# Routing by pairs of heads, moved modulation tiles and new step costs in a two-layer attention and expert-gather kernel

## Chip, cores and metric

One core of a Trainium2 chip. The metric is the device time of one execution in microseconds. All data are float32.

## What is computed

Two layers over 384 tokens, which stand as three blocks of 128: one context block and two latent blocks. A layer is two residual halves, each with a layer norm and a modulation (shift, scale, gate) that comes from a conditioning vector:

```python
x = layer_norm(ALPHA * x + g1 * token_mix(x * (1 + sc1) + sh1), ...)
x = layer_norm(ALPHA * x + g2 * peer_ffn(x * (1 + sc2) + sh2), ...)
...
q = (xt @ w_q).reshape(n, PEER_HEADS, 2, PEER_QHALF)            # 8 heads, two halves
s = jnp.einsum('nhpc,hpkc->nhpk', q, sub_keys)                  # 128 scores per half
top_s, top_i = lax.top_k(s, PEER_TOPK)                          # 16 best of each half
cand_s = top_s[:, :, 0, :, None] + top_s[:, :, 1, None, :]      # 256 sums per head
best_s, best_j = lax.top_k(cand_s.reshape(n, PEER_HEADS, -1), PEER_TOPK)
experts = jnp.take_along_axis(cand_i, best_j, axis=-1)          # 16 experts per head
gates = jax.nn.softmax(best_s, axis=-1)
a = jnp.einsum('tkd,td->tk', u_tab[e_blk], x_blk)
w = g_blk * jax.nn.gelu(a)
out = jnp.einsum('tk,tkd->td', w, v_tab[e_blk])
```

So each token has 8 x 16 = 128 experts, and each expert has one row u and one row v of 1024 numbers. `token_mix` is attention of three kinds and a Fourier mixing between an input projection (7 tiles of 256 columns) and an output projection (4 tiles).

## The kernel before

Six blocks stand in a row: 0 (context), 1 and 2 (latent) of layer 0, then 3, 4, 5 of layer 1. A mix is the attention half of one context block (mixes 0 and 2) or of both latent blocks together (mixes 1 and 3). All engines walk through one list, `SCHEDULE`, in the same order, and each does its own share of a step; they meet through semaphores that count.

**The gather.** For each of a block's 128 slots (one expert for every one of 128 tokens) GpSimd issues one indirect DMA (L589) that brings u and v, 8 KB for each partition, into a ring of 8 places (`uv_rows`). DVE takes the dot product of u with the token (L1206), ACT makes gelu, weight and a diagonal matrix (L885, L889, L893), and PE adds diagonal times v into `acc` (L701, four matmul records for a slot), which frees the place. A turn, `("gather", q, h, h + 1)`, is two slots; PE sums those of turn h - 2 in turn h (`BEHIND`), so a block has 64 turns and two more for the last sums. GpSimd waits for `route_ready` of the whole block before its first slot.

**Beside the gather.** `beside(q, steps, behind)` spreads other steps over the turns of block q in proportion to `COST`, and leaves the last `behind` turns without such steps. Beside block 0 run mix 1 and its queries, beside block 1 the routing of block 2 and the input projection of mix 2, beside block 2 the rest of mix 2, beside block 3 mix 3, beside block 4 the routing of block 5, beside block 5 nothing. "wq" steps make query and scores of a head (L816, L825), "top" takes the sixteen best of four lists (two heads), and "pick" the sixteen best sums of two heads. "pick" 4 and 5 then end the routing of all 8 heads at once: three operations over 2048 elements for either half of the index (L1167, L1169, L1170), one exponential on ACT (L1009), and the gates (L1179). At a block's end come "gate2" (L1190, L794) and in the next block "ln2", which reads `acc`; PE may not touch `acc` for the next block before that.

**Weights.** Every weight tile is 1 MB, issued by SyncE (L516) in the list's order into 3 places of `wtiles`. Until the gather starts, the ring's memory serves as 16 places more; `EARLY_TILES` counts the tiles that may use it, and the first gather waits until they are used. "mod" steps, one w_mod tile each (L721, L731), make the modulation: 5 steps (4 tiles) for each of six parts (shift, scale, gate of either half) of each layer. Those of shift 1 and scale 1 of layer 0 come first; the others are filled in between later steps by `FILL`, and what is left stands beside block 1.

In the list before, 64 tiles are early; steps `("mod", 1, 5, 1)` to `("mod", 1, 5, 4)` are left, with three tiles. All of block 0's routing, with 17 "mod" steps among its last "top" and "pick" steps, and the transposes of mix 1 ("xT") and its first projection stand ahead of the first turn.

Of the kernel before, what the change touches and what calls it, by code (L numbers as in the profile page):

```python
# [31 lines left out]
U32 = mybir.dt.uint32  # L32
# [5 lines left out]
P = 128  # L38
# [12 lines left out]
PER_TOKEN = R_H * TOPK  # L51
ALPHA = (2 * DEPTH) ** 0.25
# [71 lines left out]
def query_steps(m):  # L124
# [149 lines left out]
ROUTE = numbered(("pick",), lambda s: [s[1]] if s[2] == 5 else [])  # L274
# [36 lines left out]
EARLY_TILES = sum(s in TILES for s in SCHEDULE[:SCHEDULE.index(("xT", BLOCKS[1][0]))])  # L311
# [35 lines left out]
def hybrid_step(nc, i, o):  # L347

    ctx = ExitStack()
    with ctx:  # L350
# [662 lines left out]
        def _(dve):  # L1013
# [127 lines left out]
            def pick_experts(q, part):  # L1141
# [29 lines left out]
                if part < 5:  # L1171
                    return
# [183 lines left out]
```

## Time and profile before

| | |
|---|---|
| median of 3 runs | 2594.09 us (2585.73 to 2606.0) |
| profiled execution | 2596.99 us, span 2595.2 us |
| busy PE / DVE / ACT / POOL | 2175.1 / 1471.3 / 839.9 / 855.1 us |
| moved by DMA | 962.04 MB, mean 371 GB/s |
| gather (queue q0) | 805.36 MB |
| other loads and stores (q1) | 152.06 MB |

The time of an execution is the span from its first to its last instruction and 1.8 us around it. Busy PE counts matmuls, whose ends are modelled, so it reads a little high where PE waits between them. A block below begins and ends with the last sum of a block (708.7, 1060.6, 1446.2, 1920.9, 2254.9 us for blocks 0 to 4).

### The profile page before, as it was taken

What the parts mean: (1) busy time and instruction counts of PE and PEld (TensorE: products, weight loads), DVE (VectorE), ACT (ScalarE), POOL (GpSimd) and SP (SyncE); (2) the same over time, 40 slices, a digit from 0 to 9 for tenths busy, and PEclk for the clock granted to TensorE, in tenths of its full rate; (3) what the DMA queues carried; (4) which work ended last, traced back from release to release, by engine and by line L of the source; (5) the groups of instructions that cost most, each with busy time, mean ns of one, the idle gap of its engine ahead of it and who ended that gap; (6) DMA issues with size and microseconds to landing.
All of it is one profiled execution on the core that took longest, in us unless ns stands there. A gap on an engine that the chain in (4) does not pass through costs nothing.

```text
span 2595.2 us, 22854 instructions
## 1 busy us (share of the span) xinstructions
PE 2175.1 (84%) x7370; PEld 1179.5 (45%) x7370; DVE 1471.3 (57%) x3171; ACT 839.9 (32%) x2632; POOL 855.1 (33%) x772
## 2 busy tenths in 40 slices
PE   7997999899687888798887799999968786777775
PEld 5585655566232344354443465567523332323222
DVE  0146456456788544545668446644786767544444
ACT  2423366232222232443222237622222222222222
POOL 0001235222244443233444124422324444343331
PEclk8797999999798999899998899999979898999998
DMA  9958989799799999999999699979979999999996
GB/s 397 369 202 357 334 341 412 294 388 373 285 387 421 395 421 421 374 373 418 419 420 392 255 348 369 415 283 362 361 272 416 422 420 395 378 423 421 421 422 252
DMA packets 142631, 962.04 MB, mean 371 GB/s; under 512 B 15920, under 2 KB 24240, under 8 KB 28208
## 3 DMA queue, kind: packets, MB, share of 16 engines
q0 software_dynamic: 110592, 805.36, 76.7%
q1 hardware_dynamic: 30912, 152.06, 15.3%
q10 hardware_dynamic: 1008, 3.17, 0.3%
q8 instruction: 58, 0.95, 0.1%
q14 instruction: 61, 0.50, 0.0%
HBM read 958.17 MB, written 2.36 MB: 370 GB/s over the span
## 4 chain that ended last, share of the span: by engine, by line
PE 49%; DMA 26%; DVE 15%; issue 5%; ACT 3%; POOL 0%; SPq 0%; DVEq 0%; POOLq 0%; ACTq 0%
PE acc L701 27%; DMA uv_rows<-in_peer_uv,experts 25%; PE pair L757 8%; PE pair L816 6%; DVE products L1206 3%; PE pair L721 2%; PE pair L794 1%; PE pair L642 1%; DVE arena L1132 1%; PE pair L620 1%; DMA uv_rows<-in_w_mod 1%; ACT weight L889 1%; PE pair L731 1%; DVE arena L1167 1%; DVE arena L1169 1%
## 5 line engine op out<-in xcount | busy, mean ns | idle before, releaser
L701 PE MATMUL acc<-uv_rows,diag 128*128 128x512 f32 x3072 | 1474.6, 632 | 274.5 <-ACT diag L893 274.3
L589 POOL DMA_INDIRECT uv_rows<-in_peer_uv,experts x768 | 854.9, 1113 | 1702.2 <-PE acc L701 1372.2
L1206 DVE CUSTOM_DVE_ANT_0 products<-uv_rows,h_tok 128x1024 bf16<-128x1024 f32 x768 | 940.9, 1225 | 741.4 <-DMA uv_rows<-in_peer_uv,experts 730.5
L701 PEld LDWEIGHTS acc<-uv_rows,diag 128*128 128x128 f32 x3072 | 602.1, 202 | 1088.0 <-issue 677.0
L885 ACT ACTIVATE gelu<-dots 128x2 f32<-128x2 f32 x384 | 78.3, 204 | 1220.7 <-DVE dots L1206 1220.3
L893 ACT ACTIVATE diag<-consts,weight 128x128 f32<-128x128 f32 x768 | 260.2, 386 | 0.0
L757 PE MATMUL pair<-wtiles,hT 128*128 128x256 f32 x976 | 220.7, 385 | 13.3 <-ACT hT L849 13.3
L757 PEld LDWEIGHTS pair<-wtiles,hT 128*128 128x128 f32 x976 | 188.7, 194 | 52.9 <-issue 28.0
L889 ACT ACTIVATE weight<-gelu,gates 128x1 f32<-128x1 f32 x768 | 184.3, 287 | 12.6
L835 ACT COPY arena<-pair 128x256 f32<-128x256 f32 (+3 forms) x154 | 83.4, 549 | 281.0 <-PE pair L757 109.6
L816 PE MATMUL pair<-hT,wtiles 128*128 128x256 f32 (+1 forms) x864 | 154.2, 337 | 0.0
L816 PEld LDWEIGHTS pair<-hT,wtiles 128*128 128x128 f32 x864 | 137.9, 191 | 22.9 <-issue 10.5
L794 PE MATMUL pair<-arena,consts 128*128 128x512 f32 x40 | 34.1, 1004 | 51.5 <-DVE arena L1190 51.5
L885 ACT ACT_TABLE_LOAD x51 | 65.4, 1283 | 0.9
L1206 DVE DVE_READ_ACCUMULATOR2_ANT dots<- 128x1 f32 x768 | 63.1, 82 | 0.0
L721 PE MATMUL pair<-uv_rows,cond_s 128*32 128x256 f32 x576 | 53.8, 513 | 4.5 <-DMA uv_rows<-in_w_mod 2.1
L1031 DVE TENSOR_REDUCE maxes<-pair 128x2 f32<-128x768 f32 (+1 forms) x36 | 28.1, 780 | 50.6 <-PE pair L620 50.2
L864 ACT ACT_TABLE_LOAD x31 | 39.8, 1283 | 36.1 <-DVE neg_max L1032 36.0
L731 PEld LDWEIGHTS pair<-consts,mod_row 128*128 128x128 f32 x192 | 34.1, 256 | 35.8 <-issue 15.2
L1126 DVE MAX8 top_s<-arena 128x8 f32<-128x128 f32 x96 | 20.9, 280 | 49.1 <-ACT arena L835 49.0
L731 PE MATMUL pair<-consts,mod_row 128*128 128x2 f32 x192 | 37.1, 303 | 13.0 <-ACT mod_row L835 12.9
L1088 DVE TENSOR_REDUCE root_in<-arena 128x10 f32<-128x640 f32 x6 | 4.9, 820 | 72.7 <-ACT arena L946 72.7
(113 smaller groups left out, 1192.5 us busy)
## 6 DMA issues: line engine op xcount, KB each, us to landing
uv_rows<-in_w_mod SPq DMA_DIRECT2D x36, 1024.0 KB, 14.2
wtiles<-in_peer_wq SPq DMA_DIRECT2D x27, 1024.0 KB, 5.7
wtiles<-in_w_in SPq DMA_DIRECT2D x24, 1024.0 KB, 9.6
wtiles<-in_w_out SPq DMA_DIRECT2D x15, 1024.0 KB, 6.9
wtiles<-in_w_mod SPq DMA_DIRECT2D x12, 1024.0 KB, 12.3
uv_rows<-in_peer_uv,experts POOLq DMA_INDIRECT x768, 11.0
rows<-in_ln_g SPq DMA_DIRECT2D x12, 512.0 KB, 7.9
rows<-in_ln_b SPq DMA_DIRECT2D x12, 512.0 KB, 11.1
```

Source lines behind the costliest of these rows:

```text
L589: pool.indirect_dma_start(out=uv_rows[:, slot, :, :].rearrange("p t d -> p (t d)"), out_offset=None, in_=i["peer_uv"], in_offset=bass.Indi ...
L701: last = nc.tensor.matmul(acc[:, half, :], diag[:, slot, :], uv_rows[:, slot, 1, half * 512:(half + 1) * 512], start=False, stop=True, ski ...
L721: last = nc.tensor.matmul(dst[at:at + QUADRANT, 0, 0:TW], cond_s[:, k, :], w[:, k, :], start=(k < GROUPS_OF_PE), stop=(k >= NC - GROUPS_OF ...
L731: last = nc.tensor.matmul(dst[:, 0, 2 * k:2 * k + 2], mod_row[:, (t - 1) % 2, k * P:(k + 1) * P], const("halves"), start=True, stop=True)
L757: last = nc.tensor.matmul(dst, hT[:, k, b * P:(b + 1) * P], w[:, k, :], start=(k == 0), stop=(k == NC - 1))
L794: last = nc.tensor.matmul(dst[:, n, :], ones, z[:, n * 512:(n + 1) * 512], start=True, stop=True)
L816: last = nc.tensor.matmul(dst[:, h, 0:t], w[:, k, h * P:(h + 1) * P], hT[:, k, 0:t], start=(k == 0), stop=(k == NC - 1))
L835: last = nc.scalar.copy(out, src)
L885: nc.scalar.activation(gelu[:, slot:slot + G], dots[:, slot:slot + G], ACT.Gelu).then_inc(gelu_ready, 1)
L889: nc.scalar.activation(weight[:, slot + j:slot + j + 1], gelu[:, slot + j:slot + j + 1], ACT.Copy, scale=gates[:, q % 3, at:at + 1]).then_ ...
L893: nc.scalar.activation(diag[:, slot + j, :], ident, ACT.Copy, scale=weight[:, slot + j:slot + j + 1]).then_inc(diag_ready, 1)
L1206: nc.vector.tensor_tensor_reduce(out=products[:, :], in0=uv_rows[:, slot, 0, :], in1=h_tok[:, slot_q, :], scale=1.0, scalar=0.0, op0=ALU.m ...
```

## The change

"pick" of two heads now does all of the routing of these two: sums, sixteen best, index arithmetic for both halves in one pass over 1024 elements, exponential, gates. It exists four times for a block, not six, and each ends with its own `route_ready`; GpSimd waits for one at each 32nd slot. `FILL` has no "top" and "pick". Only block 0's first two heads are routed ahead of the first turn, the other six beside block 0, ahead of mix 1. 43 tiles are early. The 21 "mod" steps that are left go to two places: `("mod", 1, 1, 4)`, which has no tile, beside block 1, and 20 steps with 16 tiles beside block 2, between its attention and its output projection. `COST` has new numbers, and `behind` is 6, 1, 6, 6, 6 for blocks 0 to 4 instead of 2, 0, 3, 2, 3. Where some steps stand by this, in turns of the block beside which they run:

| step | before | after |
|---|---|---|
| `("pick", 0, 1)`, `("pick", 0, 2)`, `("pick", 0, 3)` | ahead of the turns | after 1, 5, 8 |
| `("proj", 1, 3)`, first of mix 1 | ahead of the turns | after 10 |
| attention steps of mix 1, first to last | after 9 to 33 | after 19 to 33 |
| `("wq", 1, 8)`, last scores of mix 1 | after 58 | after 57 |
| last "pick" of block 1 | after 62 | after 58 |
| attention steps of mix 2 | after 3 to 12 | after 3 to 9 |
| 20 "mod" steps of layer 1 | ahead of the turns and block 1 | after 11 to 25 of block 2 |
| `("outp", 2, 0)` | after 15 | after 26 |
| `("wq", 2, 8)` / last "pick" of block 3 | after 51 / 59 | after 55 / 57 |
| attention steps of mix 3 | after 12 to 35 | after 14 to 30 |
| `("wq", 3, 8)` / last "pick" of block 4 | after 59 / 62 | after 56 / 58 |
| last "pick" of block 5 | after 53 | after 50 |

The diff's core follows. It also brings code by which DVE could add some of the rows of v itself; it is for the blocks of a list that is empty, so that no instruction comes of it, and it is left out here.

```diff
+PARTS = 4
+PER_PART = PER_TOKEN // PARTS
+PART_H = R_H // PARTS
...
-    return steps + [("pick", q, 4), ("pick", q, 5)]
+    return steps
...
-    return [s for n in range(4) for s in (("top", q, n), ("pick", q, n))] + [("pick", q, 4), ("pick", q, 5)]
+    return [s for n in range(PARTS) for s in (("top", q, n), ("pick", q, n))]
...
-COST = {"mod": (3, 3), "bias": (2, 2), "xT": (3, 3), "proj": (4, 6), "norm": (4, 6), "qkT": (2, 2), "att": (3, 12),
-        "four": (0, 0), "kvout": (0, 0), "oT": (1, 1), "gate": (3, 3), "gate2": (0, 0), "outp": (4, 7),
-        "ln1": (3, 3), "h2": (4, 4), "wq": (4, 8), "top": (4, 4), "pick": (5, 5), "ln2": (4, 4)}
+COST = {"mod": (3, 3), "bias": (2, 2), "xT": (3, 3), "proj": (4, 7), "norm": (6, 6), "qkT": (3, 3), "att": (3, 8),
+        "four": (1, 2), "kvout": (0, 0), "oT": (2, 2), "gate": (3, 3), "gate2": (0, 0), "outp": (4, 7),
+        "ln1": (4, 4), "h2": (3, 3), "wq": (5, 8), "top": (5, 5), "pick": (9, 9), "ln2": (4, 4)}
...
-    return COST[step[0]][by_mix and len(BLOCKS[step[1]]) - 1] + 3 * (step[0] == "pick" and step[2] >= 4)
+    return COST[step[0]][by_mix and len(BLOCKS[step[1]]) - 1]
...
-FILL = {"kvout": 1, "qkT": 1, "att": 2, "four": 1, "ln1": 3, "h2": 1, "top": 2, "pick": 5}
+FILL = {"kvout": 1, "qkT": 1, "att": 2, "four": 1, "ln1": 3, "h2": 1}
...
-    last = queries.index(("wq", 0, R_H))
-    s += filled_in(mix_end(0), fill, FILL) + queries[:last + 1] + filled_in(queries[last + 1:], fill, FILL)
-    s += beside(0, mix_start(1) + mix_middle(1) + mix_end(1) + query_steps(1), 2)
-
-    s += beside(1, route_steps(2) + fill + mix_start(2))
-    s += beside(2, mix_middle(2) + mix_end(2) + query_steps(2), 3)
-    s += beside(3, mix_start(3) + mix_middle(3) + mix_end(3) + query_steps(3), 2)
-    s += beside(4, route_steps(5), 3)
+    first = queries.index(("pick", 0, 0)) + 1
+    s += filled_in(mix_end(0), fill, FILL) + queries[:first]
+    s += beside(0, queries[first:] + mix_start(1) + mix_middle(1) + mix_end(1) + query_steps(1), 6)
+
+    before_mix, after = [t for t in fill if t[2] < PART_G1 or t[1] == 0], [t for t in fill if t[1] and t[2] >= PART_G1]
+    s += beside(1, route_steps(2) + before_mix + mix_start(2), 1)
+    s += beside(2, mix_middle(2) + after + mix_end(2) + query_steps(2), 6)
+    s += beside(3, mix_start(3) + mix_middle(3) + mix_end(3) + query_steps(3), 6)
+    s += beside(4, route_steps(5), 6)
...
-EARLY_TILES = sum(s in TILES for s in SCHEDULE[:SCHEDULE.index(("xT", BLOCKS[1][0]))])
+EARLY_TILES = sum(s in TILES for s in SCHEDULE[:SCHEDULE.index(("wq", 0, 0))])
...
-        cand = arena[:, 4096:6144]
+        cand = arena[:, 4096:4096 + PART_H * TOPK * TOPK]
+        hit = arena[:, 4608:4608 + 2 * PART_H * TOPK * TOPK]
...
-                pool.wait_ge(route_ready, ROUTE[q])
                 if q == 0:
                     pool.wait_ge(w_used, EARLY_TILES)
                 for k in range(PER_TOKEN):
...
+                    if k % PER_PART == 0:
+                        pool.wait_ge(route_ready, PICK[(q, k // PER_PART)])
...
-                elif kind == "pick" and a[1] == 4:
-                    act.wait_ge(best_ready, ROUTE[a[0]])
+                elif kind == "pick":
+                    act.wait_ge(best_ready, PICK[a])
                     nc.scalar.activation(gate_e[:, :, :], gate_e[:, :, :], ACT.Exp).then_inc(gate_exp, 1)
...
+                link(nc.vector.tensor_tensor(c4, spread(top4[:, :, 0, :].unsqueeze(3), shape),
+                                             spread(top4[:, :, 1, :].unsqueeze(2), shape), ALU.add))
+                flat = cand.rearrange("p (h n) -> p h n", h=PART_H)
+                top_sixteen([(flat[:, h], best_s[:, PART_H * part + h], best_j[:, PART_H * part + h]) for h in range(PART_H)])
+                nc.vector.tensor_tensor(gate_e[:, :, :], best_s[:, heads, :], spread(best_s[:, heads, 0:1], [P, PART_H, TOPK]),
+                                        ALU.subtract).then_inc(best_ready, 1)
+                nc.vector.tensor_copy(top_f[:, :, :], top_i[:, lists, :])
+                nc.vector.tensor_scalar(half_j[:, :, 0, :], best_j[:, heads, :], 4, None, ALU.logical_shift_right)
+                link(nc.vector.tensor_scalar(half_j[:, :, 1, :], best_j[:, heads, :], 15, None, ALU.bitwise_and))
+                link(nc.vector.tensor_copy(half_f[:, :], half_j[:, :, :, :].rearrange("p h f k -> p (h f k)")))
+                by_slot = hit.rearrange("p (n a) -> p n a", a=TOPK)
+                link(nc.vector.tensor_tensor(by_slot, spread(half_f[:, :].unsqueeze(2), [P, 2 * PER_PART, TOPK]),
+                                             spread(iota.unsqueeze(1), [P, 2 * PER_PART, TOPK]), ALU.is_equal))
+                by_list = hit.rearrange("p (n k a) -> p n k a", k=TOPK, a=TOPK)
+                link(nc.vector.tensor_tensor(by_list, by_list, spread(top_f[:, :, :].unsqueeze(2), [P, 2 * PART_H, TOPK, TOPK]),
+                                             ALU.mult))
+                link(nc.vector.reduce_sum(picked[:, :, :, :].rearrange("p h f k -> p (h f k)"), by_slot, AX.X))
+                link(nc.vector.scalar_tensor_tensor(out=picked[:, :, 0, :], in0=picked[:, :, 0, :], scalar=float(KEYS),
+                                                    in1=picked[:, :, 1, :], op0=ALU.mult, op1=ALU.add))
...
+                link(nc.vector.tensor_scalar(experts[:, slot, at].rearrange(by_head, h=PART_H), picked[:, :, 0, :],
+                                             float(l * EXPERTS), None, ALU.add))
+                dve.wait_ge(gate_exp, PICK[(q, part)])
+                link(nc.vector.reduce_sum(gate_n[:, :], gate_e[:, :, :], AX.X))
+                link(nc.vector.reciprocal(gate_n[:, :], gate_n[:, :]))
+                nc.vector.tensor_tensor(gates[:, slot, at].rearrange(by_head, h=PART_H), gate_e[:, :, :],
+                                        spread(gate_n[:, :].unsqueeze(2), [P, PART_H, TOPK]), ALU.mult).then_inc(route_ready, 1)
+                dve.wait_ge(route_ready, PICK[(q, part)])
```

## Rows read from the trace of the kernel before

**Rows 1.** Windows, a block each: us, engines' busy us, granted clock, DMA share, GB/s.
```profile
233.60:708.70 475.10, 435.11 (x1575) 271.35 (x1573) 267.33 (x574) 188.72 (x502) 153.28 (x135) 0.95 0.89 348
708.70:1060.60 351.90, 284.81 (x704) 129.48 (x704) 225.48 (x488) 97.74 (x357) 145.98 (x128) 0.92 1.00 409
1060.60:1446.20 385.60, 321.27 (x987) 165.25 (x987) 236.31 (x515) 125.41 (x406) 148.95 (x128) 0.91 0.98 395
1446.20:1920.90 474.70, 433.00 (x1579) 270.39 (x1578) 272.47 (x580) 187.34 (x498) 143.65 (x128) 0.95 0.86 331
1920.90:2254.90 334.00, 257.19 (x521) 104.61 (x520) 222.06 (x480) 87.67 (x327) 145.02 (x128) 0.91 0.99 407
```
**Rows 2.** Windows, inside block 5, where only the gather runs.
```profile
2400.00:2420.00 20.00, 14.92 (x33) 5.75 (x32) 9.87 (x16) 5.07 (x20) 7.50 (x8) 1.00 1.01 422
```
**Rows 3.** DMA issues by line: count, size, median us to landing.
```profile
wtiles<-in_w_mod SPq DMA_DIRECT2D x12, 1024.0 KB, 12.3
```
**Rows 4.** Windows: first projection to last scores, then the tails; blocks 0 and 3.
```profile
240.60:646.80 406.20, 393.00 (x1486) 252.84 (x1487) 223.11 (x481) 168.49 (x445) 130.83 (x114) 0.98 0.92 360
1466.20:1866.40 400.20, 389.98 (x1490) 252.13 (x1491) 213.07 (x463) 164.38 (x434) 126.02 (x112) 0.98 0.89 343
646.80:708.70 61.90, 39.94 (x77) 16.54 (x75) 43.38 (x93) 14.53 (x41) 17.01 (x17) 0.78 0.71 280
1866.40:1920.90 54.50, 33.73 (x62) 13.72 (x60) 42.14 (x91) 13.36 (x36) 14.62 (x14) 0.75 0.67 268
```
**Rows 5.** Timeline of PE in the query steps beside block 0: start, us, what.
```profile
606.27 7.07 PE L816 MATMUL pair<-hT,wtiles 128*128 128x256 f32 x32
...
614.06 7.03 PE L701 MATMUL acc<-uv_rows,diag 128*128 128x512 f32 x16
620.93 7.07 PE L816 MATMUL pair<-hT,wtiles 128*128 128x256 f32 x32
```
**Rows 6.** Windows, the opening while block 0 is routed.
```profile
184.00:220.00 36.00, 25.29 (x245) 18.83 (x248) 34.73 (x149) 9.91 (x34) 0.00 (x0) 0.83 1.00 409
```
**Rows 7.** Timeline of the opening: start, us, engine, what, idle before and releaser.
```profile
172.50 0.87 DVE L1126 MAX8 top_s<-arena 128x8 f32<-128x128 f32 x4 [23.85 <-ACT arena L835]
...
177.85 0.69 DVE L1151 TENSOR_TENSOR arena<-top_s 128x512 f32<-128x512 f32 x1
...
182.92 0.88 DVE L1126 MAX8 top_s<-arena 128x8 f32<-128x128 f32 x4
...
214.16 0.29 DVE L1156 TENSOR_TENSOR gate_e<-best_s 128x128 f32<-128x128 f32 x1
...
230.83 0.29 DVE L1179 TENSOR_TENSOR gates<-gate_e,gate_n 128x128 f32<-128x128 f32 x1
...
233.64 1.07 POOL L589 DMA_INDIRECT uv_rows<-in_peer_uv,experts  x1 [233.19 <-PE pair L721]
234.62 5.70 ACT L849 ACTIVATE hT<-pair,mod_cols 128x128 f32<-128x128 f32 x16 [1.50 <-PE pair L610]
...
239.76 1.22 DVE L1206 CUSTOM_DVE_ANT_0 products<-uv_rows,h_tok 128x1024 bf16<-128x1024 f32 x1 [8.65 <-DMA uv_rows<-in_peer_uv,experts]
...
240.58 0.77 PE L757 MATMUL pair<-wtiles,hT 128*128 128x256 f32 x1 [4.83 <-ACT hT L849]
```
**Rows 8.** Timeline at the end of block 0.
```profile
690.97 1.80 POOL L589 DMA_INDIRECT uv_rows<-in_peer_uv,experts  x1 [26.37 <-DVE gates L1179]
...
693.27 1.22 DVE L1206 CUSTOM_DVE_ANT_0 products<-uv_rows,h_tok 128x1024 bf16<-128x1024 f32 x1
...
694.54 1.22 DVE L1206 CUSTOM_DVE_ANT_0 products<-uv_rows,h_tok 128x1024 bf16<-128x1024 f32 x1
```
**Rows 9.** Group of the index sums on DVE: busy us, mean ns, idle before.
```profile
L1167 DVE TENSOR_TENSOR arena<-half_f,consts 128x2048 f32<-128x2048 f32 x12 | 27.5, 2293 | 0.4
```
**Rows 10.** Timeline of ACT around the exponential of one routing.
```profile
674.59 0.31 ACT L1009 ACTIVATE gate_e<-gate_e 128x128 f32<-128x128 f32 x1
674.92 1.28 ACT L885 ACT_TABLE_LOAD   x1
```

More of the change, by code:

```diff
@@ L273 @@
 UNIT = numbered(("att",), lambda s: [unit for unit in units_of(s[1], s[2])[2:] if unit])
-ROUTE = numbered(("pick",), lambda s: [s[1]] if s[2] == 5 else [])
+PICK = numbered(("pick",), lambda s: [s[1:]])
 GATE = numbered(("gate", "gate2"), lambda s: [(BLOCKS[s[1]][0], 1) if s[0] == "gate" else (s[1], 2)])
@@ L285, in routes_before, with summed_by_dve, summed_before @@
 def routes_before(step):
-    return sum(s[0] == "pick" and s[2] == 5 for s in SCHEDULE[:SCHEDULE.index(step)])
+    return sum(s[0] == "pick" for s in SCHEDULE[:SCHEDULE.index(step)])
+SHARED_WITH_DVE = ()
+def summed_by_dve(n):
+    return n // PER_TOKEN in SHARED_WITH_DVE and n % 4 == 3
+def summed_before(n):
+    by_dve = sum(summed_by_dve(k) for k in range(n))
+    return n - by_dve, by_dve
 def mix_of(q):
@@ L470, in hybrid_step @@
         row_used = sem("row_used")
+        row_added = sem("row_added")
         gelu_ready = sem("gelu_ready")
@@ L586, in _ @@
                     slot = n % RING
+                    if k % PER_PART == 0:
+                        pool.wait_ge(route_ready, PICK[(q, k // PER_PART)])
                     if n >= RING:
-                        pool.wait_ge(row_used, n - RING + 1)
+                        by_pe, by_dve = summed_before(n - RING + 1)
+                        if summed_by_dve(n - RING):
+                            pool.wait_ge(row_added, by_dve)
+                        else:
+                            pool.wait_ge(row_used, by_pe)
                     pool.indirect_dma_start(
@@ L891, in expert_weights @@
                     for j in range(G):
+                        if summed_by_dve(first + j):
+                            continue
                         act.wait_ge(weight_ready, first + j + 1)
@@ L1142, in pick_experts @@
                 l, slot = q // 3, q % 3
-                c4 = cand.rearrange("p (h a b) -> p h a b", h=R_H, a=TOPK)
-                top4 = top_s[:, :, :].rearrange("p (h f) k -> p h f k", f=2)
-                shape = [P, R_H, TOPK, TOPK]
-                top_f = scores[:, place_in_mix(q), 0:2 * R_H * TOPK].rearrange("p (h f k) -> p h f k", f=2, k=TOPK)
-                if part < 4:
-                    heads = slice(2 * part, 2 * part + 2)
-                    two = [P, 2, TOPK, TOPK]
-                    link(nc.vector.tensor_tensor(c4[:, heads], spread(top4[:, heads, 0, :].unsqueeze(3), two),
-                                                 spread(top4[:, heads, 1, :].unsqueeze(2), two), ALU.add))
-                    flat = cand.rearrange("p (h n) -> p h n", h=R_H)
-                    top_sixteen([(flat[:, h], best_s[:, h], best_j[:, h]) for h in (2 * part, 2 * part + 1)])
@@ L1171, in pick_experts @@
-                if part < 5:
-                    return
-                link(nc.vector.scalar_tensor_tensor(out=picked[:, 0, :], in0=picked[:, 0, :], scalar=float(KEYS),
-                                                    in1=picked[:, 1, :], op0=ALU.mult, op1=ALU.add))
-                link(nc.vector.tensor_scalar(experts[:, slot, :], picked[:, 0, :], float(l * EXPERTS), None, ALU.add))
-                dve.wait_ge(gate_exp, ROUTE[q])
+                heads = slice(PART_H * part, PART_H * (part + 1))
@@ L1177, in pick_experts @@
+                at = slice(part * PER_PART, (part + 1) * PER_PART)
+                by_head = "p (h k) -> p h k"
+                link(nc.vector.tensor_scalar(experts[:, slot, at].rearrange(by_head, h=PART_H), picked[:, :, 0, :],
+                                             float(l * EXPERTS), None, ALU.add))
+                dve.wait_ge(gate_exp, PICK[(q, part)])
                 link(nc.vector.reduce_sum(gate_n[:, :], gate_e[:, :, :], AX.X))
                 link(nc.vector.reciprocal(gate_n[:, :], gate_n[:, :]))
-                nc.vector.tensor_tensor(gates[:, slot, :].rearrange("p (h k) -> p h k", h=R_H), gate_e[:, :, :],
-                                        spread(gate_n[:, :].unsqueeze(2), [P, R_H, TOPK]), ALU.mult).then_inc(route_ready, 1)
@@ L1197, in expert_dots, with add_rows @@
                     wait_drained(dve, ("H2", q))
-                for h in range(h0, min(h1, GROUPS)):
-                    for j in range(G):
+                def add_rows(h):
+                    for n in range(q * PER_TOKEN + h * G, q * PER_TOKEN + (h + 1) * G):
+                        if not summed_by_dve(n):
+                            continue
+                        slot, before = n % RING, summed_before(n)[1]
+                        dve.wait_ge(weight_ready, n + 1)
+                        if before:
+                            dve.wait_ge(row_added, before)
+                        if before == summed_before(q * PER_TOKEN)[1]:
+                            nc.vector.tensor_scalar(dve_sum[:, :], uv_rows[:, slot, 1, :], weight[:, slot:slot + 1], None,
+                                                    ALU.mult).then_inc(row_added, 1)
+                        else:
+                            nc.vector.scalar_tensor_tensor(out=dve_sum[:, :], in0=uv_rows[:, slot, 1, :],
+                                                           scalar=weight[:, slot:slot + 1], in1=dve_sum[:, :],
+                                                           op0=ALU.mult, op1=ALU.add).then_inc(row_added, 1)
+                for h in range(h0, h1):
+                    for j in range(G if h < GROUPS else 0):
                         n = q * PER_TOKEN + h * G + j
```

51 lines of the change are left out of this document (26 added, 25 removed).

## The prediction

> **What bounds the kernel now.** I cut the span at the end of each block's last sum and read each piece's engines and DMA rate [rows 1]. There are two regimes. Blocks 1, 2, 4 and 5 are DMA bound: in the last block alone the 16 engines move 422 GB/s at a share of 1.01 [rows 2], and block 1 averages 409, block 2 395, block 4 407. One slot is one row pair of 8 KB for each of 128 partitions, 1.049 MB, so a slot costs 1.049 MB / 0.422 = 2.49 us, and so does a weight tile, 1024 KB [rows 3]. Blocks 0 and 3 move only 348 and 331 GB/s. There PE is the limit: between the first projection and the last score round of the mix that runs beside the block it is busy 393 of 406.2 us and 390 of 400.2 us [rows 4]. So early rows help there only where PE has something to do with them. In the weight stage of those blocks a query step takes PE 614.06 - 606.27 = 7.8 us and two turns (of two slots each) 620.93 - 614.06 = 6.87, so a turn 3.44 us [rows 5]. A turn costs DMA 4.98 us, so beside nothing else DMA is late, beside a query step PE is.
>
> Only two places in these blocks leave PE idle: the tails after the last score round, 61.9 us in block 0 and 54.5 us in block 3, with 39.9 and 33.7 us of busy PE [rows 4]. There the gather's queue sits 26.4 us until the gates of the next block are written [rows 8]. That is what the change aims at. The opening is a third place: from 184 to 220 us DVE is busy 34.7 of 36.0 us with routing, and DMA moves 409 GB/s meanwhile [rows 6]; what it moves are the modulation tiles that stand between routing steps.
>
> **Part 1, the opening and block 0.** Before, the first gather leaves at 233.64 us, when the last early tile is used, and the first projection of mix 1 starts at 240.58 [rows 7]. After, it may leave when pair 0 of block 0 is routed. "top" takes 177.85 - 172.50 = 5.35 us [rows 7]; the sort half of a "pick" of two heads is what a "pick" is now, 182.92 - 177.85 = 5.07 us to the next "top" [rows 7]. The old ending ran once for 128 slots, 214.16 to 231.1, 17 us [rows 7]. The new one works on 1024 elements three times: between 0.69 us for 512 [rows 7] and 2.293 us for 2048 [rows 9] lies 1.22 us, 3.7 us in all; ten small operations at about 0.2 us make 2.0 us. So a pick is 10.7 us, and a block's routing 4 x (5.35 + 10.7) = 64 us on DVE against 59 us. Pair 0 is free at 177.85 + 10.7 = 188.5, the first dot follows 6.1 us later (233.64 to 239.76, rows 7), at 195. From there DVE does, in the order written, three tops (16 us), three picks (32 us), sixteen dots at 1.27 us, the distance of two of them [rows 8] (20 us) and waits some 2 us for the second slot: 265, then two more dots (2.5 us). ACT's modulation of both blocks, 5.7 us [rows 7], stands behind the weights of that turn on ACT (some 2 us), so the first projection starts near 276, 35.4 us later than now. By then PE has summed eight turns that it now sums later, and one turn less lies ahead of the last score round: 9 x 3.44 = 31.0 us taken off the PE-bound stretch. So the lead of 45 us in the first gather is spent: DVE was the limit of the opening, and PE does less useful work in it than before.
>
> In the PE-bound stretch a top and a pick stand in one turn: DVE is away from the dots for 16 us while PE has three turns and a query step queued, 3 x 3.44 + 7.8 = 18.1 us; the dots, ACT and the sum then come some 2 us late. Three such places: +6 us (0 to +15). ACT waits in each pick for the sort, but it has drained what PE needs next.
>
> The tail: from the last score round DVE has some 2 us of dots, then top and pick 16 us, then six turns, of which the ring holds four. The last four slots are released only as those are summed, near +23, and land at one per 2.49 us until +38; from the last dot's start, now at 694.54 [rows 8], to the end of the block at 708.7 are 14.2 us. So the tail is +53 instead of 61.9: -8.9 us (-22, all of PE's idle, to 0). Block 0 together: 35.4 - 31.0 + 6 - 8.9 = +1.5 us (-22 to +17).
>
> **Part 2, the tiles that move.** Three modulation tiles leave block 1: 3 x 2.49 = -7.5 us, as it is DMA bound. Sixteen come into block 2: 16 x 2.49 = +39.8 us. Block 2 moved 395 of 422 GB/s, so 385.6 x (1 - 395/422) = 25 us of idle DMA could take some of them: the term lies between +15 and +52 (the upper end adds one landing of 12.3 us [rows 3] that PE waits for). I take +39.8, because three tile slots are no more than now, and are filled ahead in either kernel. These tiles were free before: they landed while DVE routed [rows 6].
>
> Block 2's attention steps get single turns, seven for ten; if all of the block's 25 us idle lay there now, three tenths more would be 8 us: +4 us (0 to 8). The extra 5 us of DVE and the longer pauses of a pick in a DMA-bound block are covered by the ring: eight slots are 19.9 us of DMA, a pick is 10.7 us. Where the cover is thin, each of four picks costs up to what it is longer than half an old ending, 10.7 - 8.5 = 2.2 us: +4 us (0 to 9).
>
> **Part 3, block 3.** No opening here. The last score round comes three turns earlier (53 sums ahead of it, not 56): -10.3 us; stalls of picks +3 us. In the tail DVE reaches the last top at +6.7 (it still has three turns of dots, 7.6 us, as the pick before it ran long), ends the pick at +25, has the ring's eight slots until +36, the last four at +46, and 14.2 us more: 60.5 instead of 54.5, +6.0 us. Together -1.3 us (-21 to +15): the pick's idle is replaced by six turns of rows at DMA speed, behind the same DVE chain.
>
> **Part 4, the hand-overs 0 to 1 and 3 to 4.** Gathers are no longer held 26 us. But a full ring of eight is all that can land until the accumulator is read. Its 19.9 us of DMA start now at 690.97, 17.7 us before block 0 ends [rows 1, 8]; so 2.2 us is gained, -2 us each (26.4 - 19.9 = 6.5 at most, 0 at least). Block 4: longer picks, +2 us (0 to 9).
>
> Extra table loads: a pick needs exp between gelus. In the trace the load behind the exp starts at 674.92, when the exp of 0.31 us from 674.59 ends [rows 10]: 2 x 1.28 us, and nothing between. The Trainium skill, "ScalarE: Activation LUTs", section "What ACT_TABLE_LOAD costs", adds a drain of about 1.38 us to each switch, which speaks against 24 exps in place of 6; if it fell on PE in six picks of the PE-bound blocks it would be an estimated 6 x 2.8 = 17 us more. The trace does not show such a gap here, and the sum goes without it.
>
> **Sum.** +1.5 - 7.5 + 39.8 + 4 + 4 - 1.3 - 4 + 2 = +38.5 us. The profiled execution took 2597 us, 3 us over the median of 2594, so 2594 + 38 = **2632 us**.
>
> **Rivals.** *The tails close* (not slower): if the six turns kept PE fed from the last score round on, the idle of both tails, 22 + 21 us [rows 4], goes, in place of my -8.9 and +6.0: 2632 - 40 = 2592, no change. For it: the wait of 26 us at the gates is plainly gone. Against: the last pick still stands between the last scores and the last rows, and each row needs DVE. It decides if DVE reaches the last top within 2 us and finds its rows landed. *Tails close and tiles hide*: block 2's idle 25 us takes tiles as well: 2592 - 25 = 2567. For it: 395 GB/s; against: the same three tile slots. *DVE becomes the limit in the query stage*: top and pick together are away 16 us eight times in blocks 0 and 3; if PE lost 6 us at each, not 1 to 2, 8 x 5 = 40 us more: 2672. Against: DVE is busy only 223 of 406 us there [rows 4]. *The change does not release early*: no; the wait stands before each 32nd slot.
>
> **How the numbers follow.** My forecast 0.55, spread over 2605 to 2660 by its terms; tails close 0.22 (2575 to 2610); with tiles hidden 0.13 (2545 to 2575); DVE limit 0.10 (2660 to 2690). A range of 2566 to 2664 leaves out about 0.1 at each end. What a measurement of this kernel can tell from no change is about 1%, 26 us. Faster by that 0.14, within it 0.32 (tails close, and the low tenth of my forecast), slower 0.54.
>
> **What the changed profile would show.** First gather near 189 us and first projection of mix 1 near 276; no wait of the gather's queue on the gates at the ends of blocks 0 and 3; block 0 ending near 710, block 1 about 10 us shorter, block 2 some 45 us longer at 400 GB/s or more, block 3 within 15 us of 475. I am wrong if the first projection comes before 260, if the tails shrink below 45 us, or if block 2 grows by less than 25 us.

## The result, and the profile after

The changed kernel takes 2674.03 us (median of 4 runs, 2656.25 to 2688.5) against 2591.22 us: a ratio of 1.0307, interval 1.023 to 1.0384. It is 83 us slower; the forecast was 38 us slower, 2632 us, with a range of 2566 to 2664. The profiled execution took 2688.5 us.

The windows of the blocks in the changed kernel, cut at the last sum of each block as in [rows 1]. Columns: window, us, busy us of PE, PEld, DVE, ACT, POOL, granted clock, DMA share, GB/s.

```profile
193.60:720.40 526.80, 450.61 (x1686) 286.45 (x1686) 318.60 (x795) 204.59 (x526) 147.84 (x135) 0.92 0.85 322
720.40:1079.00 358.60, 282.56 (x644) 129.62 (x644) 230.46 (x523) 104.35 (x357) 141.63 (x128) 0.89 0.97 393
1079.00:1518.20 439.20, 351.33 (x1308) 183.08 (x1307) 241.48 (x550) 143.80 (x463) 139.44 (x128) 0.89 0.95 385
1518.20:1993.90 475.70, 433.06 (x1578) 270.75 (x1578) 277.05 (x615) 194.85 (x507) 144.35 (x128) 0.95 0.86 330
1993.90:2344.50 350.60, 260.26 (x521) 105.51 (x520) 227.03 (x515) 95.97 (x336) 139.50 (x128) 0.88 0.95 388
```

Blocks 1 and 4 are the surprise. Block 1 has three tiles less to fetch and is longer; block 4 fetches what it fetched before and is 16.5 us longer; both fell from a DMA rate of 409 and 407 GB/s to 393 and 388. Block 3 did not change.

The opening took different times in the profiled executions, before the change has any effect, as these windows of 60 to 100 us show. First the changed kernel, then a later one of this study (e7):

```profile
60.00:100.00 40.00, 37.80 (x259) 24.62 (x258) 3.46 (x13) 14.73 (x52) 0.00 (x0) 0.69 0.95 390
```
```profile
60.00:100.00 40.00, 36.44 (x360) 24.32 (x358) 5.57 (x21) 19.91 (x75) 0.00 (x0) 0.96 1.02 421
```

At a granted clock of 0.69 PE gets 259 matmul records done, at 0.96 it gets 360. In the profiled executions of this study the first "top" starts at 156.5 to 161.7 us where this window was granted 0.87 or more, and at 168.4 to 176.7 where it was granted 0.68 or 0.69 (172.5 in the kernel before [rows 7], 176.7 in the changed one). The edits are not the reason: the kernel before and e11 have the same opening, with the first "top" at 172.5 and 160.3 us. Why the clock differs stays open. So below block 0 is timed from its first "top". That takes most of this luck out of the comparison of blocks. Us from last sum to last sum, one profiled execution each:

| kernel | block 0 | 1 | 2 | 3 | 4 | 5 |
|---|---|---|---|---|---|---|
| before | 536.2 | 351.9 | 385.7 | 474.7 | 334.0 | 329.0 |
| changed | 543.6 | 358.7 | 439.2 | 475.8 | 350.5 | 331.0 |
| e1, sort and ending apart | 529.9 | 342.6 | 433.3 | 470.5 | 331.6 | 329.8 |
| e2, opening of before | 560.7 | 371.5 | 396.6 | 474.9 | 347.8 | 328.2 |
| e4, e1 and e2 | 552.7 | 352.2 | 375.7 | 471.3 | 331.1 | 328.0 |
| e5, top and pick together | 543.4 | 382.7 | 464.2 | 483.9 | 366.4 | 329.7 |
| e6, PE kept busy | 541.0 | 355.0 | 446.5 | 478.2 | 340.3 | 329.0 |
| e7, the best kernel | 533.6 | 354.1 | 375.7 | 470.6 | 331.6 | 330.7 |
| e9, e7, whole release | 532.1 | 352.0 | 375.7 | 470.9 | 332.0 | 330.0 |
| e10, e7, early start | 530.1 | 344.5 | 431.0 | 467.6 | 331.0 | 330.0 |
| e11, before, more free turns | 534.3 | 354.2 | 389.7 | 473.9 | 335.1 | 330.0 |
| e12, e7, fewer free turns | 536.4 | 351.6 | 375.8 | 465.3 | 330.9 | 329.7 |

**What one pick does.** The timeline of the changed kernel around a pick beside block 4 (start, us, engine, what, idle before and releaser):

```profile
2031.18 0.69 DVE L1186 TENSOR_TENSOR arena<-top_s 128x512 f32<-128x512 f32 x1
...
2032.36 3.70 PE L730 MATMUL acc<-uv_rows,diag 128*128 128x512 f32 x8 [0.27 <-ACT diag L924]
...
2032.62 1.28 ACT L1040 ACT_TABLE_LOAD   x1
...
2036.34 0.94 POOL L616 DMA_INDIRECT uv_rows<-in_peer_uv,experts  x1 [0.78 <-PE acc L730]
...
2036.47 0.23 ACT L1040 ACTIVATE gate_e<-gate_e 128x32 f32<-128x32 f32 x1 [2.57 <-DVE gate_e L1190]
...
2036.72 1.28 ACT L914 ACT_TABLE_LOAD   x1
...
2037.00 1.22 DVE L1197 TENSOR_TENSOR arena<-half_f,consts 128x1024 f32<-128x1024 f32 x1
...
2041.86 1.22 DVE L1255 CUSTOM_DVE_ANT_0 products<-uv_rows,h_tok 128x1024 bf16<-128x1024 f32 x1
...
2044.39 0.20 ACT L914 ACTIVATE gelu<-dots 128x2 f32<-128x2 f32 x1 [6.39 <-DVE dots L1255]
...
2045.45 10.93 PE L730 MATMUL acc<-uv_rows,diag 128*128 128x512 f32 x18 [9.39 <-ACT diag L924]
...
2049.51 1.99 POOL L616 DMA_INDIRECT uv_rows<-in_peer_uv,experts  x1 [12.23 <-PE acc L730]
```

DVE is away from the dots from 2031.18 to 2041.86, 10.68 us, the length that the prediction worked out. The table loads cost nothing here: ACT's next gelu comes with the dots at 2044. But the gather's queue issues nothing from 2036.34 to 2049.51, since all eight places are full, and the windows of the same stretch show what DMA does:

```profile
2040.00:2044.00 4.00, 0.00 (x0) 0.00 (x0) 3.76 (x9) 0.00 (x0) 0.00 (x0) 0.65 1.01 420
2044.00:2048.00 4.00, 2.55 (x3) 1.18 (x4) 3.90 (x7) 2.31 (x10) 0.00 (x0) 0.50 1.00 416
2048.00:2052.00 4.00, 4.00 (x7) 1.61 (x6) 3.85 (x8) 1.50 (x7) 1.99 (x1) 0.57 0.13 51
2052.00:2056.00 4.00, 4.00 (x11) 1.83 (x10) 0.00 (x0) 1.26 (x5) 1.85 (x2) 1.00 0.88 293
```

DMA works off what was issued, at full rate, long past the end of the pick, and falls idle only when DVE is at the dots again: 3.5 us in 2048 to 2052 and 1.2 in the next 4. A view of DVE alone would put the loss at the wrong time.

### The profile page after: what moved, and what is told of

Read it like the earlier page. It is cut to its first block, busy times and chain, and to the rows that moved or that the text cites. A ratio compares the mean times of both kernels' runs of the same rounds, so it can differ in the third digit from the quotient of the medians.

```text
span 2686.7 us, 23153 instructions
## 1 busy us (share of the span) xinstructions
PE 2189.2 (81%) x7370; PEld 1188.6 (44%) x7370; DVE 1501.0 (56%) x3381; ACT 884.9 (33%) x2686; POOL 833.5 (31%) x772
## 4 chain that ended last, share of the span: by engine, by line
PE 42%; DMA 25%; DVE 20%; issue 6%; ACT 5%; POOL 1%; SPq 0%; DVEq 0%; POOLq 0%; ACTq 0%
DMA uv_rows<-in_peer_uv,experts 24%; PE acc L730 23%; PE pair L786 8%; PE pair L845 3%; DVE products L1255 3%; DVE arena L1170 2%; PE pair L823 1%; PE pair L750 1%; ACT weight L918 1%; PE pair L669 1%; DVE arena L1197 1%; DVE arena L1200 1%; DVE picked L1202 1%; PE pair L647 1%; DMA uv_rows<-in_w_mod 1%
## 5 line engine op out<-in xcount | busy, mean ns | idle before, releaser
L616 POOL DMA_INDIRECT uv_rows<-in_peer_uv,experts x768 | 833.3, 1085 | 1815.2 <-PE acc L730 1585.3
L845 PE MATMUL pair<-hT,wtiles 128*128 128x128 f32 (+1 forms) x1024 | 172.9, 327 | 1.6 <-DMA sktiles<-in_sub_keys 1.6
L845 PEld LDWEIGHTS pair<-hT,wtiles 128*128 128x128 f32 x1024 | 156.4, 191 | 26.6 <-issue 14.2
L1078 DVE TENSOR_TENSOR arena<-pair,inv_sum 128x128 f32<-128x128 f32 x36 | 10.5, 292 | 83.2 <-PE pair L669 83.2
L893 ACT ACT_TABLE_LOAD x31 | 39.8, 1283 | 31.9 <-DVE neg_max L1063 31.8
L854 PE MATMUL pair<-sktiles,arena 128*128 128x128 f32 x192 | 28.5, 287 | 19.9 <-ACT arena L864 19.9
```

What stands on the lines that cost most here:

```text
L616: pool.indirect_dma_start(out=uv_rows[:, slot, :, :].rearrange("p t d -> p (t d)"), out_offset=None, in_=i["peer_uv"], in_offset=bass.Indi ...
L845: last = nc.tensor.matmul(dst[:, h, 0:t], w[:, k, h * P:(h + 1) * P], hT[:, k, 0:t], start=(k == 0), stop=(k == NC - 1))
```

## Experiments

Times are medians; ratios, with their intervals, are to the kernel before, run beside each. Block times come from one profiled execution each.

**e1: sort and ending apart.** Instructions stay the same; the ending is a step some turns later.

```diff
-steps += [("top", q, ...), ("pick", q, ...)]
+steps += [("top", q, ...), ("pick", q, ...), ("end", q, ...)]
-"pick": (9, 9),
+"pick": (4, 4), "end": (5, 5),
```

> The changed kernel, with the ending of each pick (index sums and gates) as a step of its own, some turns behind the sort. Theory P (a DVE pause of 10.7 us is longer than the ring lasts): DMA no longer falls idle 4.3 us behind each of the 12 picks beside blocks 1, 2 and 4, these blocks become 14, 14 and 17 us shorter, the time falls from 2674 by about 45 to 2630 us. Theory S (the losses come from the number of pauses, the 24 exponentials with their table loads, or the places of the steps): all of these stay, the time stays within 10 us of 2674.

2614.71 us, 1.0071 (1.0048 to 1.0094): 59 us back. Theory P holds, and theory S falls: the 24 exponentials and their table loads are all still there. In the table, blocks 1 and 4 lose 16.1 and 18.9 us, about what P expected; block 2 loses 5.9 where 14 were expected; block 0, of which P said nothing, loses 13.7, and block 3 5.3. The windows of e1's blocks 1 and 4:

```profile
698.40:1041.00 342.60, 279.90 (x645) 127.39 (x644) 230.03 (x523) 104.24 (x357) 142.16 (x128) 0.92 1.00 413
...
1944.80:2276.40 331.60, 260.22 (x520) 106.59 (x520) 226.74 (x515) 95.99 (x336) 143.44 (x128) 0.90 1.00 410
```

DVE and PE are as busy as in the changed kernel (227.03 and 226.74 us of DVE in block 4); only the DMA rate is back.

**e5: the pause made longer.** No instruction is added; the top stands right ahead of its pick.

```diff
-"top": (5, 5), "pick": (9, 9)
+"top": (0, 0), "pick": (14, 14)
```

> The changed kernel with each top moved right up against its pick, so that DVE is away 5.35 + 10.68 = 16.0 us at a time; no instruction is added or taken away. Theory P with the cover that the runs so far give (10.7 us cost DMA 4.3 us, so some 6.4 us are covered, and every further microsecond is lost): 9.6 us lost at each pick in place of 4.3, +21 us in block 1, +21 in block 4, 0 to +21 in block 2, the time 2716 to 2740 us. Theory S (the sum of DVE work counts, not the length of a pause): within 10 us of 2674.

2741.61 us, 1.0601 (1.0567 to 1.0635): 68 us more than the changed kernel, just above what P gave (2716 to 2740). Set beside each other, 24 us of block 4 that begin or lie behind a pause, first before (a pause of 5.6 us, 2108.79 to 2114.38), then e1 (5.35 us), the changed kernel (10.7) and e5 (16.0):

```profile
2109.00:2133.00 24.00, 19.69 (x41) 8.33 (x40) 16.74 (x38) 6.24 (x25) 10.52 (x11) 0.86 1.01 420
```
```profile
2032.00:2056.00 24.00, 18.67 (x40) 7.56 (x39) 16.55 (x40) 7.62 (x26) 11.33 (x10) 0.93 1.01 421
```
```profile
2040.00:2064.00 24.00, 18.55 (x37) 8.09 (x38) 15.21 (x28) 6.34 (x25) 10.31 (x8) 0.79 0.82 318
```
```profile
2137.00:2161.00 24.00, 13.98 (x28) 6.19 (x29) 17.13 (x34) 6.58 (x22) 7.26 (x6) 0.72 0.60 240
```

Against 422 GB/s [rows 2] these lose 0.1, 0.1, 24 x (1 - 318/422) = 5.9 and 10.4 us, at one pick each. Over whole blocks, against e1 and for each of four picks, the changed kernel loses 4.0 us in block 1 and 4.7 in block 4, e5 10.0 and 8.7. So in these two blocks a pause of 10.7 us costs 4.4, and 5.35 us more cost 5.0 more: up to 10.7 - 4.4 = 6.3 us are free, and beyond that nearly every microsecond is lost. In block 2 the same picks lose 1.5 us each in the changed kernel and 7.7 in e5.

The kernel before holds two lengths between: the pieces of its one ending in block 4, pauses of 7.5 us (2138.62 to 2146.12) and 9.0 us (2185.35 to 2194.31). The 24 us from the start of each:

```profile
2139.00:2163.00 24.00, 16.99 (x35) 7.35 (x36) 18.07 (x22) 8.99 (x27) 10.73 (x9) 0.86 0.96 386
```
```profile
2185.00:2209.00 24.00, 15.06 (x31) 6.36 (x31) 20.06 (x30) 6.34 (x25) 8.53 (x8) 0.86 0.95 376
```

They lose 2.0 and 2.6 us, where a cover of 6.3 us gives 1.2 and 2.7.

**e3 and e6: the clock.** In the hole behind a pick PE's granted clock falls to 0.50, the lower of its two levels (1.2 of 2.4 GHz), and the first sums run at that level. Is that part of the price? Ten matmuls of zeros, added to acc, keep PE busy; in e3 they stand at the pick, in e6 two turns later.

```diff
+elif kind == "pick" and a[0] in (2, 3, 5):
+    for k in range(10):
+        nc.tensor.matmul(acc[:, k % 2, :], const("zero"), consts[:, 0:512], start=False, ...)
```

> The changed kernel, with ten matmuls of zeros added to acc at each pick beside blocks 1, 2 and 4, so that PE has work while DVE is away (acc keeps its value). Theory C (the fall of the granted clock in the hole is part of the price, the first turn behind it takes 6.6 us instead of 3.6 and so releases the ring's places late): the first turn takes 3.6 us, each of 12 picks gives back 2 to 3 us, the time is 2638 to 2650 us. Theory P alone (the length of the pause decides): the clock rises, the time stays within 10 us of 2674.

2674.24 us, 1.0315 (1.0289 to 1.0342). This did not test the theory: at a pick PE still has two turns to sum, the zeros went ahead of them, and held four places of the ring for 8.75 us.

> The ten matmuls of zeros for each pick beside blocks 1, 2 and 4 again, but behind the two turns that PE still has to sum when the pick begins, so that they lie in PE's hole and hold no place of the ring. Theory C (the clock is part of the price): first turn behind the hole at 3.6 us in place of 6.6, 2 to 3 us back at each of 12 picks, 2640 to 2650 us. Theory P alone: within 10 us of 2674.

2668.43 us, 1.0297 (1.028 to 1.0314): within 10 us of the changed kernel, as theory P alone had it, and not the 2640 to 2650 of theory C. PE's timeline of e6 at the first pick beside block 4:

```profile
2034.94 8.75 PE L745 MATMUL acc<-consts 128*128 128x512 f32 x20
2044.50 14.00 PE L730 MATMUL acc<-uv_rows,diag 128*128 128x512 f32 x32 [0.81 <-ACT diag L934]
```
```profile
2036.00:2060.00 24.00, 22.66 (x53) 9.54 (x52) 16.93 (x29) 7.38 (x26) 9.76 (x9) 1.00 0.92 361
```

The clock stays at 1.00, the sums follow without the slow turn, and these 24 us lose 3.5 instead of 5.9. Block 4 is 10.2 us shorter, 2.5 for a pick, as theory C said for this block; block 1 is 3.7 shorter, but block 2 7.3 longer, where PE has other work for the zeros to delay (argued, not tried). In all 6 us less than the changed kernel, inside its scatter. So the clock is a part of each loss in block 4, and no remedy.

**e2 and e4: the opening of before.** All of block 0's routing and 17 "mod" steps ahead of the first turn, none beside block 2.

```diff
-    s += ... + queries[:first]
-    s += beside(0, queries[first:] + mix_start(1) + ..., 6)
+    s += ... + queries[:last + 1] + filled_in(queries[last + 1:], fill, FILL)   # "top": 2, "pick": 15
+    s += beside(0, mix_start(1) + ..., 6)
```

> The changed kernel with the opening of before: all of block 0's routing and 17 modulation steps ahead of the first turn, 4 steps beside block 1, none beside block 2; the routing by pairs stays. Theory T (a tile in a DMA bound block costs its transfer, and the early first gather is spent by DVE): block 2 shrinks by 16 x 2.49 = 40 us, block 1 grows by 7, block 0 ends 0 to 10 us earlier; the time falls to about 2637 us. Rival (the lead of 40 us in the first gather is worth something): block 0 ends 20 to 35 us later and the time is 2655 to 2670.

2654.6 us, 1.0248 (1.0213 to 1.0283). Block 2 is 42.6 us shorter, as theory T has it, block 1 12.8 longer and block 0 17.1 longer, so that the time lies above T's 2637. That looks like the rival, a lead worth something. But ACT's timeline of e2's opening points to another cause:

```profile
171.17 0.23 ACT L1040 ACTIVATE gate_e<-gate_e 128x32 f32<-128x32 f32 x1 [9.45 <-DVE gate_e L1190]
...
187.18 0.23 ACT L1040 ACTIVATE gate_e<-gate_e 128x32 f32<-128x32 f32 x1 [13.89 <-DVE gate_e L1190]
```

ACT walks the list in order. The exponential of a pair now stands between the query steps, ACT waits there for DVE's sort, and the scores of the next heads are not drained meanwhile. First "top" to first gather took 88.1 us, 61.1 before [rows 7]. ACT's waits ahead of this exponential over the whole kernel (us, times, longest), in e2 (110.4 in e4) and then in e7, the best kernel below, which moves it:

```profile
ACT gate_e L1040 <- DVE gate_e L1190: 110.5, 24, 13.9
```
```profile
ACT gate_e L1042 <- DVE gate_e L1197: 16.6, 6, 5.4
```

> Both edits of the two runs before at once, so that what is left of the change is the routing by pairs with its release of 32 slots. Theory P with T: the two gains add up, 2674 - 45 - 37 = 2592 us, the time of the kernel before, less what the shorter end of block 0 gives (9 us): 2583. Rival (they overlap, or the pairs cost something of their own): 2605 to 2625 us.

2589.23 us, 0.9986 (0.9969 to 1.0002). The 2592 was expected from gains of 45 and 37 us; the measured ones, 59 and 19, sum to 2595, and the run is 6 below that. Block by block they do not add up. In block 2 the short picks alone take off 5.9 us, the absence of the tiles alone 42.6, and both together 63.5: a long pick costs this block 1.5 us with the 16 tiles in it and 5.2 without them. Why is open. The tail's 9 us are not to be seen, but the same wait of ACT is still in it (88.1 us again).

**e7: the best kernel.** e4, with the exponential moved into the ending, and the endings of block 0 behind all of its queries.

```diff
-elif kind == "pick":          # ACT
+elif kind == "end":
     act.wait_ge(best_ready, PICK[a])
...
+    s += [t for t in queries[:last + 1] if t not in ends]
+    s += filled_in(queries[last + 1:-1], fill, FILL) + ends[:1]
+    s += beside(0, ends[1:] + mix_start(1) + ..., 6)
```

> The routing by pairs with the sort and the ending as separate steps, the exponential in the ending (so that ACT does not wait in the opening for a sort while it has scores to drain), and the opening of before: all queries, tops and sorts and 17 modulation steps and the first ending ahead of the first turn. Theories P and T together: no pause over 6 us beside the DMA bound blocks, no tile in block 2, the tails of blocks 0 and 3 as short as with the pairs: 2592 - 9 - 5 = 2575 to 2585 us. Rival (the pairs cost as much as the shorter tails give): 2587 to 2600.

2565.97 us, 0.991 (0.9888 to 0.9933): 23 us faster than before and 108 faster than the changed kernel, better than expected. First "top" to first gather is 56.8 us, and block 0 is 19.1 us shorter than e4's; two things moved in it at once, so neither is priced alone. Its blocks 1 and 2:

```profile
691.70:1045.80 354.10, 287.61 (x705) 132.38 (x704) 230.38 (x523) 106.24 (x366) 148.38 (x128) 0.91 1.00 408
1045.80:1421.50 375.70, 312.77 (x988) 161.48 (x987) 241.12 (x550) 133.40 (x415) 147.49 (x128) 0.93 0.99 405
```

**e10: e7 with the changed opening.** The two differ in the opening and the place of 16 tiles and no more.

> The other half of the comparison with the best kernel: same split of sort and ending, same place of the exponential, but the opening of the changed kernel, with its first gather at pair 0 and its 16 tiles beside block 2. Theory T (16 tiles beside a DMA bound block cost their transfer, the early first gather brings at most 5 us): block 2 is 45 to 50 us longer than the best kernel's, block 1 some 10 us shorter, block 0 within 5 us, the time 2600 to 2612 us. Rival (the lead of the first gather is worth 20 us): 2580 to 2592 us.

2613.92 us, 1.0094 (1.0077 to 1.0111), 48 us above e7. Block 2 is 55.3 us longer, block 1 9.6 shorter, block 0 3.5 shorter. Theory T, with more than it asked for (45 to 50 us in block 2, 2600 to 2612 in all): the lead of 40 us in the first gather (16.9 us behind the first "top" in place of 56.8) is worth 3.5 us, and 16 tiles in a DMA bound block cost their 40 us of transfer and 15 more. The 15 stand in the DMA rate, 405 GB/s in e7's block 2 above and 391 in e10's; what lowers it was not looked into.

```profile
1036.30:1467.30 431.00, 346.24 (x1308) 181.15 (x1307) 240.82 (x550) 143.84 (x463) 141.70 (x128) 0.90 0.96 391
```

**e8: the cost numbers of before**, with 9 for a pick.

> The changed kernel with the cost numbers of before for all steps but pick, which keeps 9. Theory P: the places of the steps move by one to three turns, no pause gets shorter, within 10 us of 2674. Rival S (the new spread is what costs): the loss goes down by 20 us or more.

2683.87 us, 1.0347 (1.0323 to 1.0371): 10 us above the changed kernel, so the new numbers are not what costs.

**e9, e11, e12: release by 32 slots, and free turns.** e9 holds the next block's gather until all its pairs are routed, e11 gives the kernel before the new numbers of free turns, and e12 gives e7 the old ones.

```diff
 # e9, gather's queue
-if k % PER_PART == 0:
-    pool.wait_ge(route_ready, PICK[(q, k // PER_PART)])
+if k == 0 or q == 0 and k % PER_PART == 0:
+    pool.wait_ge(route_ready, PICK[(q, PARTS - 1 if q else k // PER_PART)])
 # e11 on before: behind 2, 0, 3, 2, 3 -> 6, 1, 6, 6, 6;  e12 on e7: the reverse
```

> The best kernel so far (sort and ending apart, opening of before, 2566 us) with one edit: beside blocks 0 to 4 the gather of the next block waits until all four pairs are routed, as it did before the change; nothing else moves. Theory R (the release of 32 slots is what shortens the tails): the gather's queue waits for the gates again at the ends of blocks 0 and 3, their tails grow from 54 and 52 to 60 or more, the time goes up by 8 to 20 us, to 2574 to 2586. Rival (the ring's eight places limit the start of a block, so early rows bring nothing): 2562 to 2570 us.

2568.45 us, 0.9901 (0.9884 to 0.9917). The rival was right in its number, and for a reason that neither theory had: the queue does not wait for gates at all. Its only such wait is the one ahead of the first gather (waits of POOL: us, times, longest):

```profile
POOL uv_rows L618 <- DVE gates L1219: 232.8, 1, 232.8
```

> The kernel before with one thing of the change: the numbers that keep the last turns of a block free of other steps (6, 1, 6, 6, 6 in place of 2, 0, 3, 2, 3). Theory B (the 26 us wait at the gates was a matter of where the last routing step stands, not of releasing whole blocks): the wait at the ends of blocks 0 and 3 shrinks below 10 us, the tails by 5 to 8 us each, the time goes to 2575 to 2585. Rival (only routing by pairs shortens the tails): the same steps are pushed together ahead of the tail, the time stays within 8 us of 2590.

2590.82 us, 1.0003 (0.9986 to 1.0021). Here, too, the wait of 26 us at the ends of blocks 0 and 3 is gone (POOL's waits hold no gates), and it brings nothing. The stretches ahead of the last scores took 395.1 and 405.9 us in place of 407.3 and 420.4, and the tails 71.2 and 68.0 in place of 60.8 and 54.4. Here a tail is measured from PE's last score record to the last sum, and a stretch from the first projection (block 0) or from the last sum of block 2 (block 3). Theory B falls, and so does its rival's cause.

> The best kernel (2566 us, released by 32 slots) with the numbers of before for the free turns: 2, 0, 3, 2, 3. Theory R (the release by pairs makes the place of the last pick unimportant, since only the last 32 slots need it): within 6 us of 2566. Theory B (the place decides): the tails of blocks 0 and 3 grow by 5 us or more each, 2574 to 2585.

2566.54 us, 0.9911 (0.9881 to 0.9942), as theory R said in its number; since e9 is as fast without the release by pairs, R's reason is not shown. The tails are 41.4 and 35.8 us, 13 and 16 shorter than e7's, and the stretches 16.0 and 11.0 longer (410.4 and 429.5 for 394.4 and 418.5).

## Why the prediction was wrong

**The step that failed** is in part 2: "the ring: eight slots are 19.9 us of DMA, a pick is 10.7 us", with 4 us for block 2, 2 for block 4 and none for block 1. The runs showed a cover of 6.3 us in its place, and 4.4 us lost at each pick of blocks 1 and 4. A full ring is not what covers a pause. Of the 19.9 us a place is taken up even when nothing queues: from its issue to its dot 199.61 - 193.64 = 6.0 us in the empty queue of the opening, and from the dot after a pause to the issue into the freed place 2049.51 - 2041.86 = 7.65 us. That leaves an estimate of 19.9 - 13.6 = 6.3 us, and 6.3 is what e1 and e5 measured. That they agree to the tenth is partly luck: both terms were read after the result, at one place each, and the second holds first sums at the lower clock. Both numbers were near at hand. The first stands in [rows 7] (6.1 us), the second in the first pause of before shown above, from its end to the next issue (2122.03 - 2114.38 = 7.65 us):

```profile
2114.38 1.23 DVE L1206 CUSTOM_DVE_ANT_0 products<-uv_rows,h_tok 128x1024 bf16<-128x1024 f32 x1
...
2122.03 0.94 POOL L589 DMA_INDIRECT uv_rows<-in_peer_uv,experts  x1 [7.08 <-PE acc L701]
```

The bound "10.7 - 8.5 = 2.2 us" for a pick compared it with half an ending of before, which was itself over the cover and lost 2.0 and 2.6 us, and took that for free.

**What each term came to** (e1 against the changed kernel gives the price of the long picks, e1 against before the rest):

- Picks: 61 us by the blocks' rows (13.7, 16.1, 5.9, 5.3, 18.9 and 1.2), 59 by the medians; the forecast had 6 + 4 + 3 + 2 = 15. The 45 us between are the whole miss of 83 - 38. Blocks 1 and 4 make 33 of them, by the step named above. Block 0 makes 8 by this count: 9.7 us of its price lie in the stretch, where 6 were forecast, and 4.0 in the tail, whose forecast had the long pick in it and held. Through which waits was not traced.
- Tiles and attention: e1's blocks 1 and 2 against before are -9.3 and +47.6, the forecast -7.5 (-9.5 with the hand-over) and +39.8 + 4. Block 2 is right in its sum and partly by luck: e10 against e7 prices the tiles at 55.3 us, 15 more than their term and outside its range, and without them block 2 became 10 us shorter than before, where +4 was forecast for its attention. That the tiles could hide, the rival's 25 us, was wrong.
- The opening: from the first "top" the first gather came after 16.9 us (forecast 16.0), the first projection of mix 1 after 104.2 (103.5).

```profile
193.64 1.08 POOL L616 DMA_INDIRECT uv_rows<-in_peer_uv,experts  x1 [193.19 <-DVE gates L1212]
...
199.61 1.23 DVE L1255 CUSTOM_DVE_ANT_0 products<-uv_rows,h_tok 128x1024 bf16<-128x1024 f32 x1 [6.88 <-DMA uv_rows<-in_peer_uv,experts]
...
280.92 10.01 PE L786 MATMUL pair<-wtiles,hT 128*128 128x256 f32 x32 [11.19 <-ACT hT L878]
```

- The PE bound stretch and the tails, against [rows 4]:

```profile
280.90:667.50 386.60, 364.19 (x1418) 241.22 (x1419) 209.69 (x471) 161.53 (x402) 102.77 (x94) 0.97 0.84 314
```
```profile
667.70:720.40 52.70, 37.36 (x76) 15.57 (x75) 33.93 (x93) 15.62 (x46) 18.62 (x18) 0.84 0.90 356
1939.00:1993.90 54.90, 41.17 (x84) 17.21 (x83) 37.93 (x99) 17.59 (x54) 20.32 (x19) 0.88 0.89 347
```

The stretch beside block 0 is 386.6 us (forecast 406.2 - 31.0 + 6 = 381.2), the tail 52.7 (53). In block 3 the three turns did not come off the stretch and the tail grew by 0.4, not 6; the sum is right by luck (+1.1 for -1.3). More than that, the tail was the wrong thing to price. e11 and e12 move its length from 36 to 71 us with the time unchanged, since what leaves it comes back, within some 5 us, in the stretch ahead: PE is busy 427 to 434 us of block 3 in before, the changed kernel, e7, e11 and e12, however the block is cut. The 26.4 us wait at the gates [rows 8] was idle time of a queue that was not late.

- Extra exponentials: e1 has all 24, and its blocks 0 and 3 are 6.3 and 4.2 us shorter than before, so the 17 us that they might have cost PE there are not seen. The load at 2036.72 begins 0.02 us behind the exponential, and ACT then waits 6.39 us for the dots. The drain of about 1.38 us that the Trainium skill, "ScalarE: Activation LUTs", section "What ACT_TABLE_LOAD costs", adds to a switch does not show in this trace.

None of the prediction's three signs of being wrong came: the first projection was late enough, the tails were over 45 us and block 2 grew by 53.5. What gave it away was what it expected to see beside them: block 1 was to be some 10 us shorter and is 6.7 longer, and block 2 was to run at 400 GB/s or more and ran at 385.

In the description of the kernel one number is wrong: the ring's memory serves as 8 more places for weight tiles, not 16 (a place and a tile are both 8 KB for a partition). No term rests on it.

What stays open: e7's 23 us over before are made of block 2 (10.0), block 3 (4.1), block 0 (2.6) and block 4 (2.4), less 2.2 in block 1 and 1.7 in block 5, in the profiles. That is 15, with the opening's luck beside it; the other 8 are not placed. e9 and e12 show that neither the release by pairs nor the free turns earn it. That the shorter pieces do, below 6 us where before one ending came in pieces of 7.5 and 9.0 us, fits the measured cover and the 4.6 us that these two lose in block 4, but was not tried by itself.

## What to carry to other kernels

The cover that a ring of buffers gives against a pause of a consumer is its depth in transfer time less the way of one buffer through an empty pipe (issue to landing, use, release): here 19.9 - 13.6 = 6.3 us, not 19.9. Cut work that shares the consumer's engine into pieces below that: here a stream at full DMA rate did not notice them. With the pieces put together, and no instruction added, nearly each microsecond above the cover was lost. Before a wait or a tail is priced, move it with a one-number edit: if the time stays, it was slack.

## What was not expected of the hardware

Behind a hole of 9.39 us PE resumes at a granted clock of 0.50. Of the 18 matmul records at 2045.45 the last ten come at 0.43 us each, so the first eight, one turn, take 10.93 - 4.3 = 6.6 us, where the turn at 2032.36 took 3.70. Kept busy with zeros PE stays at 1.00, and block 4 gains 2.5 us for a pick. In the opening the window of 60 to 100 us was granted 0.68 or 0.69 in some executions and 0.87 to 1.00 in others, and the first "top" moved by up to 20 us with it; a profile of such a kernel is best read from a mark behind it.
